# When each weight quarter of a seven-product group is loaded

## The chip, the cores and the metric

One core of a Trainium2 chip (trn2) runs the whole kernel. The metric is the device time of one execution in microseconds (us); the median of the runs is compared.

## What is computed

One layer of a bidirectional hybrid encoder on 512 tokens of width 1024: a half feed-forward network (SwiGLU, inner width 2816), a mixer (HGRN2 and RG-LRU heads), a second half feed-forward network, and a final norm. The change lies in the second feed-forward network, of which the reference computes

```python
def swiglu(h, w1, w3, w2):
    return (jax.nn.silu(h @ w1) * (h @ w3)) @ w2

h = modulate(rms_norm(x, ffn2_norm[l]), sh3, sc3)
x = x + 0.5 * g3[:, None, :] * swiglu(h, ffn2_w1[l], ffn2_w3[l], ffn2_w2[l])
```

All data are float32.

## The kernel before

Every float32 matmul is done as three float32r matmuls: a matrix is split into an upper part (a copy, by ScalarE) and a lower part (source less upper part, by VectorE), and upper x upper, upper x lower and lower x upper are summed in PSUM. Weights arrive by DMA in units of 128x1024 in the two halves of the tile `raw`; ScalarE writes `whi`, VectorE `wlo`, TensorE (PE) multiplies.

The up projection of the second network (`second_up`) handles the first 4 of 22 column blocks of w1 and w3 as such plain units (`up_step`). The other 18 column blocks are taken two at a time; two column blocks of w1 or of w3 are one group, so there are 18 groups: 9 pairs `j`, in each `s` = 0 (w1) and `s` = 1 (w3). A group is a 2x2 block product by a seven-product scheme (as Strassen's): instead of 8 products of quarter size, 7 products of sums of weight quarters with sums of token quarters ("token forms", tile `forms`, made once before the first group). Each product is 4 blocks of 3 matmuls of 128x256, so a group has 84 matmuls (lines 1879 to 1881).

How one group's weights are made:

- SyncE (queue SP, `load_group`) loads quarters 0 and 1 into `sraw_a[s]`, each twice (lines 422, 423), and quarter 2, the third, into `sraw_b[s]` (line 424). `sraw_a[0]` and the two `sraw_b` are tiles of their own, `sraw_a[1]` is the tile `raw`. The loads of a group wait until all four splits of the group two before it, the last in the same buffers, are done (line 435).
- GpSimd (POOL) waits for all three (line 505) and issues an accumulating DMA that adds quarter 3, the fourth, onto the two middle slots of `sraw_a[s]` (`add_fourth`, line 506). Then `long_sums` makes two more sums, `xs[0]` from slots of `sraw_a` (line 515) and `xs[1]` from `xs[0]` and `sraw_b` (line 517). Its order is sums of a group, fourth quarter of the next, sums of the next, and so on.
- ScalarE (`group_upper`, line 670) and VectorE (`group_lower`, line 1299) split the seven weight operands in four parts: parts 0 and 1 the four slots of `sraw_a` (into `whi`, `wlo`), part 2 the two sums `xs`, part 3 the third quarter (into `hix`, `lox`). Each of VectorE's splits counts up `slo_done`, four to a group.
- PE (`product`) runs products 0 to 6; products 0, 2, 4 and 6 wait for parts 0, 1, 2 and 3. ScalarE may begin part 0 of the next group after product 1 of the present one, part 1 after product 3, part 2 after product 5, part 3 after product 6.
- VectorE's order in one group (`group_phase`): parts 0 and 1 of the next group, the middle sums of the present one's products (`middle_sums`), part 2, `last_sums`, part 3, and for `s` = 1 the gated product.

Before the groups VectorE makes the lower parts of the four token forms (`form_lower`), two ahead of `up_step` 2 and two ahead of `up_step` 3. After the groups the down projection begins: SyncE loads its first two units into `raw` (line 439) when all splits are done (line 437), ScalarE and VectorE split them (lines 539 and 1061), PE goes on at line 1805.

Each engine takes its instructions in the order in which they are written; between engines there are only semaphores, and a `wait_ge` holds everything behind it on its engine.

Of the kernel before, what the change touches and what calls it, by code (L numbers as in the profile page):

```python
# [56 lines left out]
GROUPS = 2 * PAIRS  # L57
# [36 lines left out]
def build(nc, xt, wu, ws, wada, c_rows, vecs_in, bd_in, consts_in, out):  # L94
    with ExitStack() as ctx:
# [11 lines left out]
        def sem(name):  # L107
            return ctx.enter_context(nc.semaphore(name))
# [57 lines left out]
        sraw_b = (sraw_b0, sraw_b1)  # L166
# [64 lines left out]
        def cols(hf):  # L231

            return slice(hf * HT, hf * HT + HT)
# [58 lines left out]
        silu_done, gate_prod, ghi_done, glo_done = sem("silu_done"), sem("gate_prod"), sem("ghi_done"), sem("glo_done")  # L292
        half_done, x_part = sem("half_done"), sem("x_part")
        base_loaded = [sem(f"base_loaded{i}") for i in range(2)]
        sum_loaded = [sem(f"sum_loaded{i}") for i in range(2)]
        xs_done, shi_done, slo_done, prod_done = sem("xs_done"), sem("shi_done"), sem("slo_done"), sem("prod_done")
        p1_copied, evac_done, silu2_done, g2_done = sem("p1_copied"), sem("evac_done"), sem("silu2_done"), sem("g2_done")
# [51 lines left out]
        def quarter(j, s, q):  # L349

            if isinstance(j, int):
                return ws[8 * j + 4 * s + q]
            return ws[bass.ds(8 * j + (4 * s + q), 1)].rearrange("a p n -> p (a n)")

        def twice(ap):
            return ap.unsqueeze(1).broadcast_to([P, 2, T])
# [40 lines left out]
        @block.sync  # L397
        def _(sp_):
            sp_.dma_start(vecs[:], vecs_in).then_inc(vecs_loaded, 16)
            sp_.dma_start(ident[:], consts_in[:, 0:P]).then_inc(vecs_loaded, 16)  # L400
            for i in range(4):
                n = KD // 4
                sp_.dma_start(x[:, n * i:n * i + n, :], xt[n * P * i:n * P * i + n * P].rearrange("(d p) t -> p d t", p=P)
                              ).then_inc(x_loaded[i], 16)
            for q in range(BLOCKS):
                for i in range(4):
                    n = 4 * q + i
                    sp_.dma_start(early[:, q, 2 * i:2 * i + 2, :].rearrange("p k c -> p (k c)"), wada[n]
                                  ).then_inc(first_loaded[n], 16)
                if q < 2:  # L410
                    for u in range(2):
                        sp_.dma_start((raw, raw2)[q][:, u, :], wu[2 * q + u]
                                      ).then_inc((raw_loaded, extra_loaded)[q][u], 16)

            def unit_pair(j):
                for s in range(2):
                    sp_.wait_ge(lo_done, 2 * j + (s - 1))
                    sp_.dma_start(raw[:, s, :], wu[bass.ds(2 * j + s, 1)].rearrange("a p n -> p (a n)")
                                  ).then_inc(raw_loaded[s], 16)

            def load_group(j, s):
                for i in range(2):
                    sp_.dma_start(sraw_a[s][:, 2 * i:2 * i + 2, :], twice(quarter(j, s, i))).then_inc(base_loaded[s], 16)
                sp_.dma_start(sraw_b[s][:], quarter(j, s, 2)).then_inc(base_loaded[s], 16)

            with sp_.Fori(2, U_DOWN2 // 2 - 1) as j:
                unit_pair(j)
            load_group(0, 0)
            with sp_.Fori(U_DOWN2 // 2 - 1, U_DOWN2 // 2) as j:
                unit_pair(j)  # L430
            sp_.wait_ge(lo_done, U_DOWN2)
            load_group(0, 1)
            with sp_.Fori(1, PAIRS) as j:
                for s in range(2):
                    sp_.wait_ge(slo_done, 8 * j + (4 * s - 4))
                    load_group(j, s)
            sp_.wait_ge(slo_done, 4 * GROUPS)
            for u in (U_DOWN2, U_DOWN2 + 1):
                sp_.dma_start(raw[:, u % 2, :], wu[u]).then_inc(raw_loaded[u % 2], 16)
            with sp_.Fori(U_DOWN2 // 2 + 1, N_UNITS // 2) as j:  # L440
                unit_pair(j)
            for hf in range(2):
                for d in range(KD):
                    sp_.wait_ge(out_ready, KD * hf + d + 1)
                    sp_.dma_start(out[d * P:(d + 1) * P, cols(hf)], outt[:, d, cols(hf)]).then_inc(stored, 16)
            sp_.wait_ge(stored, 16 * 2 * KD)
# [3 lines left out]
        def _(pool):  # L450
# [51 lines left out]

            def add_fourth(j, s):

                pool.wait_ge(base_loaded[s], 48 * j + 48)
                pool.dma_start(sraw_a[s][:, 1:3, :], twice(quarter(j, s, 3)), accum_op=ALU.add
                               ).then_inc(sum_loaded[s], 16)

            def long_sums(j, s):

                if not (isinstance(j, int) and j == 0 and s == 0):
                    pool.wait_ge(slo_done, 8 * j + (4 * s - 1))
                pool.wait_ge(base_loaded[s], 48 * j + 48)
                pool.wait_ge(sum_loaded[s], 16 * j + 16)
                nc.gpsimd.tensor_tensor(xs[:, 0, :], sraw_a[s][:, 2, :], sraw_a[s][:, 0, :], ALU.add).then_inc(xs_done, 1)
                pool.wait_ge(xs_done, 4 * j + (2 * s + 1))
                nc.gpsimd.tensor_tensor(xs[:, 1, :], xs[:, 0, :], sraw_b[s][:], ALU.add).then_inc(xs_done, 1)

            add_fourth(0, 0)
            long_sums(0, 0)  # L520
            add_fourth(0, 1)
# [11 lines left out]
        def _(act):  # L533
# [119 lines left out]
            def group_upper(j, s, part):  # L653

                if isinstance(j, int) and j == 0 and s == 0:
                    if part < 2:
                        act.wait_ge(unit_used, U_DOWN2 - 1 + part)
                else:
                    act.wait_ge(prod_done, 14 * j + (7 * s - (5, 3, 1, 0)[part]))
                if part != 2:  # L660
                    act.wait_ge(base_loaded[s], 48 * j + 48)
                if part < 2:
                    act.wait_ge(sum_loaded[s], 16 * j + 16)
                    src, dst = sraw_a[s][:, 2 * part:2 * part + 2, :], hi4[:, 2 * part:2 * part + 2, :]
                elif part == 2:
                    act.wait_ge(xs_done, 4 * j + (2 * s + 2))
                    src, dst = xs[:], hix[:, 0:2, :]
                else:
                    src, dst = sraw_b[s][:], hix[:, 2, :]
                nc.scalar.activation(dst, src, ACT.Copy).then_inc(shi_done, 1)  # L670
# [386 lines left out]
        def _(dve):  # L1057
# [232 lines left out]
            def group_lower(j, s, part):  # L1290

                dve.wait_ge(shi_done, 8 * j + (4 * s + part + 1))
                if part < 2:
                    src, up, dst = (t[:, 2 * part:2 * part + 2, :] for t in (sraw_a[s], hi4, lo4))
                elif part == 2:
                    src, up, dst = xs[:], hix[:, 0:2, :], lox[:, 0:2, :]
                else:
                    src, up, dst = sraw_b[s][:], hix[:, 2, :], lox[:, 2, :]
                nc.vector.tensor_tensor(dst, src, up, ALU.subtract).then_inc(slo_done, 1)  # L1299
# [51 lines left out]
            def form_lower(i):  # L1351

                f, t = FORM_ORDER[i]
                dve.wait_ge(fhi_done, i + 1)
                nc.vector.tensor_tensor(forms[:, f - 1, 1, :], t32[:, t, :], forms[:, f - 1, 0, :], ALU.subtract
                                        ).then_inc(flo_done, 1)
# [19 lines left out]
            def second_up():  # L1376

                up_step(1, 0, 0, 0)
                dve.wait_ge(h32_done, KD)
                token_sum(0, h_right[:, 4:8, :], h_left[:, 4:8, :])  # L1380
                token_sum(1, h_right[:, 4:8, :], h_right[:, 0:4, :])
                up_step(1, 1, 1, 0)
                dve.wait_ge(t32_done, 1)
                token_sum(2, h_right[:, 0:4, :], token_form(0))
                dve.wait_ge(t32_done, 3)
                token_sum(3, h_left[:, 0:4, :], token_form(1))
                for f in range(2, PLAIN):
                    if f < 4:
                        form_lower(2 * f - 4)
                        form_lower(2 * f - 3)  # L1390
                    up_step(1, f, f % 2, f // 2)
                group_lower(0, 0, 2)
                group_lower(0, 0, 3)
                group_phase(0, 0)
                group_phase(0, 1)
                with dve.Fori(1, PAIRS - 1) as j:
                    group_phase(j, 0)
                    group_phase(j, 1)
                group_phase(PAIRS - 1, 0)
                group_phase(PAIRS - 1, 1, last=True)  # L1400
# [989 lines left out]
```

## Time and profile before

| | us |
|---|---|
| median of 3 runs | 1060.54 (1059.61 to 1061.08) |
| the profiled execution | 1062.33 |
| its span, first to last instruction | 1060.7 |
| TensorE busy | 1035.7 (98%) |
| VectorE, ScalarE, GpSimd busy | 663.3, 458.5, 144.5 |

Times in the rows are microseconds from the start of the span. A row of a timeline gives start, duration, engine, line, operation and operands; in brackets stands how long the engine had been idle before it and what it waited for. Runs of like instructions that follow each other are one row ("x2"). Matmuls overlap in their pipeline, so the step from one start to the next is what counts, not the duration of one. SPq is the SyncE queue that issues DMAs; a DMA's row is its issue, not its transfer.

### The profile page before, as it was taken

The numbers are of one execution on the slowest core, as the hardware profiler recorded it, in microseconds if no ns is written. First come the engines' busy times: TensorE is split into PE (matmuls) and PEld (weight loads), VectorE is DVE, ScalarE is ACT, GpSimd is POOL, SyncE is SP. The second block draws the span as 40 slices with busy tenths as digits, with TensorE's granted clock in tenths as the row PEclk, the third lists the DMA queues.
The fourth block names the chain that finished last, engine by engine and source line by source line (L and its number), as shares of the span: only waits on it lengthen the run. The fifth ranks groups of instructions, "written<-read, shape, count | busy, mean of one in ns | idle before, by whom it ended". The sixth has DMA issues, their size and how long they took to land.

```text
span 1060.7 us, 15637 instructions
## 1 busy us (share of the span) xinstructions
PE 1035.7 (98%) x5642; PEld 881.0 (83%) x5642; DVE 663.3 (63%) x913; ACT 458.5 (43%) x633; POOL 144.5 (14%) x136
## 2 busy tenths in 40 slices
PE   8999999999999999999999989999999999999997
PEld 6778888888888888787778868878999999988887
DVE  3557777743422337658999996477677777654333
ACT  4342222222322224577977972364444444433221
POOL 0101111100000100000100000202444443300100
PEclk8999999999999999999999999999999999999999
DMA  9648888822232224222111111234657576332222
GB/s 353 267 146 290 283 292 290 289 98 94 98 99 99 99 80 149 96 66 76 60 60 61 61 41 60 80 114 125 179 149 202 154 197 158 109 120 91 92 96 80
DMA packets 50826, 147.21 MB, mean 139 GB/s; under 512 B 4832, under 2 KB 7136, under 8 KB 50656
## 3 DMA queue, kind: packets, MB, share of 16 engines
q1 hardware_dynamic: 37376, 105.55, 28.7%
q0 software_dynamic: 13408, 41.10, 14.3%
q8 instruction: 27, 0.44, 0.2%
q14 instruction: 15, 0.12, 0.0%
HBM read 144.53 MB, written 2.10 MB: 138 GB/s over the span
## 4 chain that ended last, share of the span: by engine, by line
PE 72%; issue 9%; DMA 7%; DVE 7%; ACT 2%; SPq 1%; POOL 1%; DVEq 0%; POOLq 0%; ACTq 0%
PE psum L1805 20%; PE psum L1807 20%; PE psum L1806 19%; DMA raw<-ws 4%; DMA sraw_b<-ws 3%; PE psum L2194 2%; PE psum L1879 1%; PE psum L1881 1%; PE psum L1880 1%; DVE wlo L1061 1%; ACT whi L670 1%; PE psum L2046 1%; DVE wlo L1299 1%; PE psum L2133 1%; PE psum L2021 1%
## 5 line engine op out<-in xcount | busy, mean ns | idle before, releaser
L1061 DVE TENSOR_TENSOR wlo<-raw,whi 128x1024 fp32r<-128x1024 f32 x130 | 162.8, 1253 | 228.9 <-ACT whi L539 227.6
L539 ACT ACTIVATE whi<-raw 128x1024 fp32r<-128x1024 f32 x128 | 135.4, 1058 | 379.2 <-PE psum L1807 369.5
L1805 PE MATMUL psum<-hhi,whi 128*128 128x512 f32 x608 | 242.7, 399 | 3.0 <-DVE wlo L1061 1.6
L1807 PE MATMUL psum<-hhi,wlo 128*128 128x512 f32 x608 | 236.9, 390 | 0.0
L1806 PE MATMUL psum<-hlo,whi 128*128 128x512 f32 x608 | 236.8, 389 | 0.0
L1805 PE MATMUL psum<-ghi,whi 128*128 128x512 f32 (+2 forms) x384 | 143.4, 373 | 1.4 <-DVE wlo L1061 1.4
L1807 PE MATMUL psum<-ghi,wlo 128*128 128x512 f32 (+2 forms) x384 | 142.6, 371 | 0.0
L1806 PE MATMUL psum<-glo,whi 128*128 128x512 f32 (+2 forms) x384 | 142.6, 371 | 0.0
L1805 PEld LDWEIGHTS psum<-hhi,whi 128*128 128x128 f32 x608 | 114.2, 188 | 32.7 <-issue 4.0
L1807 PEld LDWEIGHTS psum<-hhi,wlo 128*128 128x128 f32 x608 | 114.1, 188 | 24.3
L1806 PEld LDWEIGHTS psum<-hlo,whi 128*128 128x128 f32 x608 | 114.2, 188 | 23.3 <-issue 1.2
L1805 PEld LDWEIGHTS psum<-ghi,whi 128*128 128x128 f32 x384 | 72.3, 188 | 14.0 <-DVE wlo L1061 1.6
L1806 PEld LDWEIGHTS psum<-glo,whi 128*128 128x128 f32 x384 | 72.3, 188 | 12.5
L1807 PEld LDWEIGHTS psum<-ghi,wlo 128*128 128x128 f32 x384 | 72.3, 188 | 12.6
L1076 DVE CUSTOM_DVE_ANT_0 ada<-ada,csr 128x1024 f32<-128x1024 f32 x56 | 66.2, 1219 | 0.0
L1879 PE MATMUL psum<-forms,whi 128*128 128x256 f32 x216 | 61.1, 283 | 0.0
L1880 PE MATMUL psum<-forms,whi 128*128 128x256 f32 x216 | 61.1, 283 | 0.0
L1881 PE MATMUL psum<-forms,wlo 128*128 128x256 f32 x216 | 61.1, 283 | 0.0
L456 POOL TENSOR_TENSOR sq<-sq 128x1024 f32<-128x1024 f32 x3 | 7.4, 2456 | 371.0 <-ACT sq L549 371.0
L1299 DVE TENSOR_TENSOR wlo<-sraw_a,whi 128x1024 fp32r<-128x1024 f32 x18 | 30.9, 1752 | 31.7 <-ACT whi L670 31.7
L2194 PEld LDWEIGHTS psum<-qk 128*128 128x128 f32 x272 | 35.3, 191 | 10.2 <-issue 5.8
L2194 PE MATMUL psum<-qk 128*128 128x128 f32 x272 | 37.1, 276 | 5.2 <-DVE qk L1598 3.1
(263 smaller groups left out, 1814.5 us busy)
## 6 DMA issues: line engine op xcount, KB each, us to landing
raw<-wu SPq DMA_DIRECT2D x132, 512.0 KB, 3.3
ada<-wada POOLq DMA_DIRECT2D x56, 512.0 KB, 4.9
sraw_a<-ws SPq DMA_DIRECT2D x18, 512.0 KB, 4.1
raw<-ws SPq DMA_DIRECT2D x18, 512.0 KB, 4.3
early<-wada SPq DMA_DIRECT2D x16, 512.0 KB, 15.5
sraw_b<-ws SPq DMA_DIRECT2D x18, 256.0 KB, 4.5
sraw_a<-ws POOLq DMA_DIRECT2D x9, 512.0 KB, 5.7
raw<-ws POOLq DMA_DIRECT2D x9, 512.0 KB, 5.7
```

Of the source, the lines that this page charges most:

```text
L539: nc.scalar.activation(whi[:, slot, :], raw[:, slot, :], ACT.Copy).then_inc(hi_done, 1)
L670: nc.scalar.activation(dst, src, ACT.Copy).then_inc(shi_done, 1)
L1061: nc.vector.tensor_tensor(wlo[:, slot, :], raw[:, slot, :], whi[:, slot, :], ALU.subtract).then_inc(lo_done, 1)
L1076: nc.vector.tensor_tensor_reduce(ada[:, k % 4, :], ada[:, k % 4, :], csr[:], 1.0, 0.0, ALU.mult, ALU.add, modt[:, k:k + 1]).then_inc(ada_a ...
L1299: nc.vector.tensor_tensor(dst, src, up, ALU.subtract).then_inc(slo_done, 1)
L1805: nc.tensor.matmul(dst, a, rhi, start=start, stop=False)
L1806: nc.tensor.matmul(dst, a, rlo, start=False, stop=False)
L1807: return nc.tensor.matmul(dst, b, rhi, start=False, stop=stop)
L1879: nc.tensor.matmul(dst, a, rhi, start=(k == 0 and i < 6), stop=False, skip_group_check=(i == 6))
L1880: nc.tensor.matmul(dst, a, rlo, start=False, stop=False, skip_group_check=(i == 6))
L1881: ins = nc.tensor.matmul(dst, b, rhi, start=False, stop=(k == KD // 2 - 1), skip_group_check=(i == 6))
L2194: ins = nc.tensor.matmul(dst[:, i * P:(i + 1) * P], k, q, start=True, stop=True)
```

## The change

The third quarter gets a semaphore of its own, `third_loaded`. SyncE asks for quarters 0 and 1 of a group once part 1 of the group two before it is split, and for the third quarter once part 3 is. GpSimd issues the fourth quarter when quarters 0 and 1 are there; it waits for the third between its two sums. ScalarE waits for the third only ahead of part 3. VectorE's part 1 waits in addition for GpSimd's first sum, which reads `sraw_a`, since part 1 now frees that buffer. The first units of the down projection are asked for two splits earlier. Apart from this, the four `form_lower` stand together behind `up_step` 2.

```diff
+        third_loaded = [sem(f"third_loaded{i}") for i in range(2)]
 ...
             def load_group(j, s):
+
+                if not (isinstance(j, int) and j == 0):
+                    sp_.wait_ge(slo_done, 8 * j + (4 * s - 6))
                 for i in range(2):
                     sp_.dma_start(sraw_a[s][:, 2 * i:2 * i + 2, :], twice(quarter(j, s, i))).then_inc(base_loaded[s], 16)
-                sp_.dma_start(sraw_b[s][:], quarter(j, s, 2)).then_inc(base_loaded[s], 16)
+                if not (isinstance(j, int) and j == 0):
+                    sp_.wait_ge(slo_done, 8 * j + (4 * s - 4))
+                sp_.dma_start(sraw_b[s][:], quarter(j, s, 2)).then_inc(third_loaded[s], 16)
 ...
                 for s in range(2):
-                    sp_.wait_ge(slo_done, 8 * j + (4 * s - 4))
                     load_group(j, s)
-            sp_.wait_ge(slo_done, 4 * GROUPS)
+            sp_.wait_ge(slo_done, 4 * GROUPS - 2)
 ...
             def add_fourth(j, s):
 
-                pool.wait_ge(base_loaded[s], 48 * j + 48)
+                pool.wait_ge(base_loaded[s], 32 * j + 32)
 ...
-                pool.wait_ge(base_loaded[s], 48 * j + 48)
                 pool.wait_ge(sum_loaded[s], 16 * j + 16)
                 nc.gpsimd.tensor_tensor(xs[:, 0, :], sraw_a[s][:, 2, :], sraw_a[s][:, 0, :], ALU.add).then_inc(xs_done, 1)
+                pool.wait_ge(third_loaded[s], 16 * j + 16)
                 pool.wait_ge(xs_done, 4 * j + (2 * s + 1))
 ...
-                if part != 2:
-                    act.wait_ge(base_loaded[s], 48 * j + 48)
+                if part == 3:
+                    act.wait_ge(third_loaded[s], 16 * j + 16)
 ...
                 dve.wait_ge(shi_done, 8 * j + (4 * s + part + 1))
+                if part == 1:
+                    dve.wait_ge(xs_done, 4 * j + (2 * s + 1))
 ...
                 for f in range(2, PLAIN):
-                    if f < 4:
-                        form_lower(2 * f - 4)
-                        form_lower(2 * f - 3)
                     up_step(1, f, f % 2, f // 2)
+                    if f == 2:
+                        for i in range(4):
+                            form_lower(i)
```

## Rows read from the trace of the kernel before

**Rows 1.** The page: the span, and part 1, engine TensorE.

```profile
span 1060.7 us, 15637 instructions
...
PE 1035.7 (98%) x5642; PEld 881.0 (83%) x5642; DVE 663.3 (63%) x913; ACT 458.5 (43%) x633; POOL 144.5 (14%) x136
```

**Rows 2.** Timeline of TensorE: a plain unit, groups' first and last matmuls, down projection.

```profile
728.10 0.50 PE L1805 MATMUL psum<-hhi,whi 128*128 128x512 f32 x1 [0.19 <-DVE wlo L1061]
...
739.11 0.28 PE L1879 MATMUL psum<-hhi,whi 128*128 128x256 f32 x1
...
781.06 0.39 PE L1879 MATMUL psum<-hhi,whi 128*128 128x256 f32 x1 [1.48 <-DVE wlo L1299]
...
925.24 0.28 PE L1880 MATMUL psum<-hlo,hix 128*128 128x256 f32 x1
925.36 0.28 PE L1881 MATMUL psum<-hhi,lox 128*128 128x256 f32 x1
927.07 0.50 PE L1805 MATMUL psum<-ghi,whi 128*128 128x512 f32 x1 [1.44 <-DVE wlo L1061]
```

**Rows 3.** Timeline of GpSimd, and the landing times of line 506's DMAs.

```profile
745.22 2.19 POOL L517 TENSOR_TENSOR xs<-xs,sraw_b 128x512 f32<-128x512 f32 x1
...
756.29 1.29 POOL L515 TENSOR_TENSOR xs<-sraw_a 128x512 f32<-128x512 f32 x1 [4.55 <-DMA sraw_a<-ws]
...
772.57 1.20 POOL L506 DMA_DIRECT2D sraw_a<-ws  x1 [2.28 <-DMA sraw_b<-ws]
778.63 1.28 POOL L515 TENSOR_TENSOR xs<-sraw_a 128x512 f32<-128x512 f32 x1 [4.87 <-DMA sraw_a<-ws]
779.99 2.15 POOL L517 TENSOR_TENSOR xs<-xs,sraw_b 128x512 f32<-128x512 f32 x1
783.10 1.20 POOL L506 DMA_DIRECT2D raw<-ws  x1 [0.96 <-DMA sraw_b<-ws]
789.08 1.30 POOL L515 TENSOR_TENSOR xs<-raw 128x512 f32<-128x512 f32 x1 [4.77 <-DMA raw<-ws]
...
842.14 2.15 POOL L517 TENSOR_TENSOR xs<-xs,sraw_b 128x512 f32<-128x512 f32 x1
844.75 1.20 POOL L506 DMA_DIRECT2D raw<-ws  x1 [0.47 <-issue]
...
912.86 1.30 POOL L515 TENSOR_TENSOR xs<-raw 128x512 f32<-128x512 f32 x1 [4.56 <-DMA raw<-ws]
...
DMA to landing us min/median/max: 5.3/5.7/6.3
```

**Rows 4.** The page, part 6: the third quarters; last figure us from issue to landing.

```profile
sraw_b<-ws SPq DMA_DIRECT2D x18, 256.0 KB, 4.5
```

**Rows 5.** Timelines of VectorE and GpSimd around the third plain unit.

```profile
724.80 2.16 POOL L517 TENSOR_TENSOR xs<-xs,sraw_b 128x512 f32<-128x512 f32 x1
...
725.73 2.31 DVE L1061 TENSOR_TENSOR wlo<-raw,whi 128x1024 fp32r<-128x1024 f32 x1
```

**Rows 6.** Timelines of VectorE, SyncE and ScalarE at the end of the groups.

```profile
913.89 3.59 DVE L1299 TENSOR_TENSOR wlo<-raw,whi 128x1024 fp32r<-128x1024 f32 x2 [2.31 <-ACT whi L670]
...
921.22 0.83 SPq L439 DMA_DIRECT2D raw<-wu  x2
...
924.70 1.06 ACT L539 ACTIVATE whi<-raw 128x1024 fp32r<-128x1024 f32 x1 [2.95 <-PE psum L1881]
```

**Rows 7.** DMA rate, GB/s in slices of 0.25 us, from issues at 744.14 (SyncE), 772.57 (GpSimd).

```profile
GB/s 0 0 0 0 25 8 147 336 360 393 410 393 410 401 418 385 401 402 418 270 66 0 0 0 0 0 0 0 0 0 0 66 0 66 74 131 180 139 197 139
...
GB/s 0 0 0 0 0 0 0 0 33 49 66 90 188 205 229 180 213 205 205 205 229 303 410 393 369 369 328 385 369 385 434 410 393 352 188 107 25 25 0 0
```

**Rows 8.** Timelines of VectorE and SyncE at the boundary of rows 3.

```profile
774.41 0.68 DVE L1299 TENSOR_TENSOR lox<-sraw_b,hix 128x512 fp32r<-128x512 f32 x1
775.26 0.96 SPq L423 DMA_DIRECT2D raw<-ws  x2
...
779.67 3.56 DVE L1299 TENSOR_TENSOR wlo<-sraw_a,whi 128x1024 fp32r<-128x1024 f32 x2 [4.58 <-ACT whi L670]
```

## The prediction

> **What bounds the kernel now.** I read the page first, then TensorE's own timeline through the stage of the seven-product groups, then GpSimd's, VectorE's and SyncE's timelines at one group boundary, and last the DMA activity around single loads. The page says that TensorE (PE) is busy for 98% of a 1060.7 us span [rows 1]. So the change can only win what PE loses inside the touched stage. The 18 groups of 84 matmuls run from 739.11 to 925.36, one start every 0.12 us when nothing is waited for [rows 2]. That is 186.25 us against 1511 x 0.12 = 181.32: 4.93 us are lost at group boundaries (1.48 us of idle before 781.06 is the largest, and VectorE's split of the first two weight quarters ends it). A group without a wait takes 84 x 0.12 = 10.08 us. Next, the first matmul of the second down projection starts 1.71 us after the last product's, 1.6 more than the usual step, of which 1.44 is shown as idle behind VectorE [rows 2]. Ahead of the stage, PE idles 0.19 us at 728.10 and its first matmul takes 0.50 [rows 2]; with the slow start I put this at 0.3. Everything that can be won is 4.9 + 1.6 + 0.3 = 6.8 us, 0.64%.
>
> **Who makes the groups late.** GpSimd runs one serial loop per group: sum (L515), sum (L517), issue the fourth quarter's accumulating DMA of the next group (L506), wait for it, sum again. At one boundary: 778.63 first sum, 779.99 + 2.15 = 782.14 second sum done, 783.10 issue, 789.08 next first sum [rows 3]. This loop's period over 15 groups is (912.86 - 756.29) / 15 = 10.44 us [rows 3], more than PE's 10.08. Of the 10.44, the two sums are 3.51. The fourth quarter takes about 5.8 from its issue to the next sum (landing 5.7 in the median, 5.3 to 6.3; 5.98 and 6.06 at this boundary). The rest, about 1.1, is GpSimd waiting to issue, because the third quarter of that buffer has not landed; where nothing is waited for, the step from sum to issue is 0.47 (842.14 + 2.15 to 844.75) [rows 3]. PE starts a group 2.43 us after GpSimd's first sum for it (778.63 to 781.06) [rows 2, 3]. As a test of this reading: GpSimd's sum for group 2 starts 756.29 - (739.11 + 10.08) = 7.10 us into group 1; it may slip to 10.08 - 2.43 = 7.65 before PE stands; 15 slips of 0.36 make 5.4; 7.10 + 5.4 - 7.65 = 4.85, against the 4.93 lost.
>
> **The change, part by part.** (1) SyncE loads quarters 0 and 1 once VectorE's second split (part 1) is done, not after its fourth (part 3): some 3.7 us earlier (917.48 against 921.22 at the last group [rows 6]). Each load then has two waits on SyncE. Behind the first stand this buffer's third quarter and all later loads, behind the last the two first weight units of the down projection; the counts rise in the order in which VectorE makes them, so no load is overtaken. (2) GpSimd no longer waits for the third quarter before it issues the fourth. This takes out the 1.1 us down to 0.47, so the loop becomes 3.51 + 0.47 + D = 3.98 + D, where D is issue to next sum. With D = 5.8 it is 9.78, below PE's 10.08. Quarters 0 and 1 are there by then: they are asked for about 4.8 after a first sum, at worst wait for a fourth whose data ends 9.3 after it, take 2.6 and some 0.6 to land, which is 12.5, against the issue at 9.8 + 4.0 = 13.8. (3) GpSimd waits for the third quarter between its sums instead. Behind that wait stands the next fourth quarter. The third is asked for when part 3 is done, in the first half of a group, and lands 4.5 us later in the median [rows 4]; its reader comes about a group after, so I cost it at nothing. Were it late, each us would be a us of the loop, bounded by the 1.1 that the same load costs now. (4) VectorE's part 1 waits for GpSimd's first sum. That sum takes 1.3 and starts with the split of part 0, which ends later; middle sums and part 2 are queued behind it. Cost nothing, at most the 0.1 by which sum and split could miss each other. (5) Moving four splits of the token forms behind VectorE's work for the third plain unit: VectorE's weight split at 725.73 took 2.31, ending 1.08 after GpSimd's sum (724.80 + 2.16 = 726.96) [rows 5]. The forms no longer stand ahead of it, but that sum may still hold it until just about when PE wants it, so of 0.3 I take 0.2 to 0.3. The forms now keep VectorE busy after that unit, but their first reader is the first group's second product, 12 x 0.12 = 1.44 us after 739.11 and some 12 us after 728.10, so I cost their move at nothing; were VectorE late there, PE would stand by as much. (6) At the end, raw units may load after part 1 of the last group (913.89 + 3.59 = 917.48) rather than at 921.22 [rows 6], 3.6 us earlier. ScalarE, idle 2.95 us before 924.70 [rows 6], then starts about 3 us sooner, and VectorE's split is ready before PE's last product: the 1.6 us go. Nothing stands in for them, since PE's own products end last.
>
> **What the loads now collide with.** This is the open term. Alone, two quarters and a third stream at about 400 GB/s (0.52 MB each, 1.3 us), their data rising 1.0 to 1.5 us after SyncE's issue [rows 7]. A fourth quarter's data rises 2.0 us after its issue and runs to 5.25, near 205 GB/s once up [rows 7]. Today a load issued 2.7 us behind a fourth quarter (775.26 against 772.57) gets no data through until that one is done, at 5.25: first come, first served, on the same engines [rows 7, 8]. Now order them after the change. The fourth is issued 0.47 after GpSimd's second sum ends, data at +2.5. VectorE's second split ends 1.09 after that same sum (779.67 + 3.56 = 783.23 against 782.14), because it stands still beside it [rows 3, 8]; SyncE issues 0.17 later (774.41 + 0.68 = 775.09 to 775.26) [rows 8], data at +1.26 + 1.0 to 1.5 = +2.3 to 2.8. A dead heat, in every group as long as GpSimd's loop sets the pace, and at its head: group 2's fourth would be issued at 745.22 + 2.19 + 0.47 = 747.88 [rows 3], as the second buffer's early load arrives. If the fourth goes first, D stays 5.8. If one quarter slips ahead, D grows by 1.3 less about 0.6 that the fourth loses in its slow rise anyway: D = 6.5. If both do, by 2.6 less 0.6: D = 7.8.
>
> The rows show a later transfer waiting for the whole earlier one. The Trainium skill, "DMA: Bandwidth & Descriptors", section "Queues, rings and completion order", says that each DMA engine goes round-robin between queues and changes only after a whole packet, some 9 to 17 descriptors. By that rule one quarter, but not the second, would pass ahead of the fourth, the middle case; no row here has a plain load ahead of a fourth quarter, so the trace neither confirms nor refutes it.
>
> **The sum.** PE's loss in the groups is the start plus 15 slips less the slack: (D - 1.31) + 15 x (3.98 + D - 10.08) - 7.65 = 16 D - 100.5, never below 0 (D - 1.31 is 747.88 + D less 749.19). It is 0 up to D = 6.28, equals today's 4.9 at 6.59, and each further 0.1 us costs 1.6. I take D = 6.5, the middle of the three: the heat is even, its first entrant by the figures above is one quarter (+2.3 against +2.5), and the second quarter, half a microsecond later, comes behind the fourth. Loss 3.5, so 1.4 won. With 1.6 and 0.3: 3.3 us. The profiled execution, 1062.3 us with 1.6 outside its span, is 1.8 above the median of the runs, 1060.5; taken from either, the difference is the same, and the prediction is for the median: 1060.5 - 3.3 = 1057.2. A D of 6.3 to 6.7 gives 0.3 to 6.7 of loss, so 1053.9 to 1060.4 for this case.
>
> **The rivals.** *The fourth always goes first.* D stays near 5.8, GpSimd gains 0.3 on PE in each group, and once it is ahead, part 1 is held by PE's fourth product, the load falls well behind the fourth and the heat is over. All 4.9 go: 1060.5 - 6.8 = 1053.7. For it: every row in which the two meet today has the fourth in front. Against: today the load is asked for much later.
>
> *The loads go first, and it is slower.* Place: the DMA engines, when quarters 0 and 1 are asked for within about 0.3 us of the fourth. It decides from D = 6.7, where 16 x 6.7 - 100.5 = 6.7 eats all that can be won. At D = 7.0 the loss is 11.5: 1060.5 + 6.6 - 1.9 = 1065.2; with both quarters ahead in all groups 24.3: 1078. For it: the loop has no slack once D passes 6.1, and being late keeps the heat alive. Against: the second quarter is issued half a microsecond after the first (0.96 for the two [rows 8]), when the fourth is already queued.
>
> *No net effect.* The loop keeps its 10.44 and the end is held by something else, such as ScalarE's copy of the first sums: within 1 us of 1060.5.
>
> **How the numbers follow.** One quarter ahead 0.42, fourth first 0.35, loads first 0.15, no effect 0.08. About 0.2% (2.1 us) is what a measurement of this kernel can tell from no change. Below 1058.4 lie the fourth-first case and some 6 in 10 of the middle one: 0.35 + 0.25 = 0.60. Above 1062.6 lie loads first and a thin edge of the middle case: 0.18. The rest, 0.22, is no change. Range 1053.0 to 1066.0: the fourth-first case whole, the middle one whole, and the slower one to just above D = 7.0.
>
> **What would show it.** Right: PE's step from the last product to the down projection falls from 1.71 to about 0.2, and GpSimd's wait before L506 is near 0.47 throughout. The deciding row is GpSimd's issue-to-next-sum: 5.8 with group spacing 10.08 is the first rival, 6.5 with spacing near 10.5 in the later groups the forecast, above 6.7 the slower one. A GpSimd wait between its two sums would refute part (3), and a VectorE wait for the sum before part 1 would refute part (4).

## The result, and the profile after

The changed kernel takes 1052.66 us (median of 4 runs, 1052.61 to 1053.07) against 1060.36 us of the kernel before (4 runs, 1059.61 to 1061.08): a ratio of 0.9928, 95% interval 0.9915 to 0.9940, that is 6.4 to 9.0 us less. The forecast was 1057.2 with a range of 1053.0 to 1066.0: the direction is right, and the time lies 0.34 us below the range, next to the 1053.7 of the first rival, the fourth quarter always going first.

TensorE's timeline of after, at the boundary that lost 1.48 us before and at the end of the stage [rows 2]; columns are start, duration, engine, line, operation, operands:

```profile
736.48 0.28 PE L1886 MATMUL psum<-hhi,whi 128*128 128x256 f32 x1
...
776.67 0.28 PE L1888 MATMUL psum<-hhi,lox 128*128 128x256 f32 x1
776.79 0.28 PE L1886 MATMUL psum<-hhi,whi 128*128 128x256 f32 x1
...
917.79 0.28 PE L1888 MATMUL psum<-hhi,lox 128*128 128x256 f32 x1
917.91 0.40 PE L1812 MATMUL psum<-ghi,whi 128*128 128x512 f32 x1
```

From the last matmul of one group to the first of the next it is 0.12 us (776.67 to 776.79), and the stage takes 917.79 - 736.48 = 181.31 us, which is 1511 x 0.12 = 181.32: none of the 4.9 us lost at group boundaries is left. The step to the down projection is 0.12 us, where it was 1.71.

GpSimd's timeline of after, over three turns of its loop and at one late one, which answers [rows 3]; in brackets the idle time before a row and what ended it:

```profile
751.89 2.15 POOL L522 TENSOR_TENSOR xs<-xs,sraw_b 128x512 f32<-128x512 f32 x1
755.04 1.20 POOL L511 DMA_DIRECT2D raw<-ws  x1 [1.00 <-DMA raw<-ws]
763.80 1.29 POOL L519 TENSOR_TENSOR xs<-raw 128x512 f32<-128x512 f32 x1 [7.56 <-DMA raw<-ws]
765.16 2.16 POOL L522 TENSOR_TENSOR xs<-xs,sraw_b 128x512 f32<-128x512 f32 x1
767.27 1.19 POOL L511 DMA_DIRECT2D sraw_a<-ws  x1
773.48 1.29 POOL L519 TENSOR_TENSOR xs<-sraw_a 128x512 f32<-128x512 f32 x1 [5.02 <-DMA sraw_a<-ws]
774.86 2.16 POOL L522 TENSOR_TENSOR xs<-xs,sraw_b 128x512 f32<-128x512 f32 x1
776.96 1.20 POOL L511 DMA_DIRECT2D raw<-ws  x1
...
878.93 1.28 POOL L519 TENSOR_TENSOR xs<-raw 128x512 f32<-128x512 f32 x1 [5.92 <-DVE lox L1306]
```

VectorE's row for the second split of one of these turns, and SyncE's queue of after at the three, the loads of quarters 0 and 1:

```profile
764.83 3.58 DVE L1306 TENSOR_TENSOR wlo<-raw,whi 128x1024 fp32r<-128x1024 f32 x2 [4.39 <-ACT whi L675]
```

```profile
755.29 0.95 SPq L427 DMA_DIRECT2D sraw_a<-ws  x2
...
768.58 0.94 SPq L427 DMA_DIRECT2D raw<-ws  x2
...
778.27 0.94 SPq L427 DMA_DIRECT2D sraw_a<-ws  x2
```

Two numbers per turn decide the case; I call them the lead and D. The lead is how long the fourth quarter is issued on GpSimd before the early load of the other buffer is issued on SyncE; D is the time from the fourth's issue to the next first sum, as in the prediction. At 767.27 the lead is 768.58 - 767.27 = 1.31 and D = 773.48 - 767.27 = 6.21; at 776.96 the lead is 1.31 again. Of the nine turns from 744 to 830, seven have a lead of 1.31 to 1.33 and one 1.22, with D from 5.4 to 6.2. Once, at 755.04, GpSimd had to wait 1.00 for quarters 0 and 1, the lead was 0.25, and D was 8.76. The slack at the head of the stage covered that one. While GpSimd sets its own pace a turn takes 8.9 to 9.9 us, below TensorE's 10.08, so it gains on TensorE; from about 850 on it waits for VectorE to release the tile of the sums (the row at 878.93) and turns at TensorE's pace: four turns of 10.07 to 10.09 and a last one of 9.99.

Not all of the difference between the two traces is the change. The windows view of the first 40 us, before and then after (columns: stretch, its length, then busy time and count of PE, PEld, DVE, ACT, POOL; granted clock, DMA share, GB/s):

```profile
0.00:40.00 40.00, 35.91 (x223) 26.72 (x224) 18.59 (x35) 15.64 (x23) 2.60 (x9) 0.91 0.89 338
```

```profile
0.00:40.00 40.00, 35.27 (x232) 26.32 (x232) 20.55 (x37) 17.44 (x25) 2.34 (x8) 1.00 0.90 346
```

In that execution of before the granted clock was 0.91 in the mean there, because it stood at the lower of its two levels, 1.2 GHz, for a while (0.51 from 14.40 to 21.30, against 1.00 in after); up to then the two were alike, TensorE busy for 5.93 and 5.95 us from 7.60 to 14.40. So TensorE is some 2.1 us late by the time the touched stage comes near. From there on after gains 0.5 us up to the first group (of which 0.3 at the fourth plain unit), 4.94 in the groups (186.25 less 181.31) and 1.59 at the down projection (1.71 less 0.12): 7.0 us, which agrees with the 7.7 of the medians within its interval.

### The profile page after: what moved, and what is told of

It reads as the page before. It is cut to its first block, busy times and chain, and to the rows that moved or that the text cites. A ratio compares the mean times of both kernels' runs of the same rounds, so it can differ in the third digit from the quotient of the medians.

```text
span 1051.4 us, 15642 instructions
## 1 busy us (share of the span) xinstructions
PE 1030.4 (98%) x5642; PEld 878.6 (84%) x5642; DVE 659.8 (63%) x913; ACT 462.1 (44%) x633; POOL 139.3 (13%) x136
## 4 chain that ended last, share of the span: by engine, by line
PE 86%; issue 6%; DVE 4%; DMA 2%; SPq 1%; ACT 1%; POOL 0%; DVEq 0%; ACTq 0%; POOLq 0%
PE psum L1812 20%; PE psum L1814 20%; PE psum L1813 20%; PE psum L1888 6%; PE psum L1887 6%; PE psum L1886 6%; PE psum L2201 2%; DMA early<-wada 2%; PE psum L2140 1%; PE psum L2142 1%; PE psum L2141 1%; PE psum L2215 1%; PE psum L2169 1%; PE psum L2002 1%; SPq L409 0%
## 5 line engine op out<-in xcount | busy, mean ns | idle before, releaser
L1886 PEld LDWEIGHTS psum<-forms,whi 128*128 128x128 f32 x216 | 41.5, 192 | 0.0
```

Of the source, the lines that this page charges most:

```text
L1886: nc.tensor.matmul(dst, a, rhi, start=(k == 0 and i < 6), stop=False, skip_group_check=(i == 6))
```

## The experiments

Two questions stood after the result. The first is which part of the change pays; the expectations of the first two experiments call it theory A that the fourth no longer waits for the third quarter, and theory B that quarters 0 and 1 are asked for earlier. The second is whether the lead matters. **Order of arrival**: whichever of the two transfers gets to the DMA engines first is served first; the change wins because GpSimd issues the fourth at once after its second sum, 1.3 us ahead of the load, and an issue later by some tenths would lose the gain and more. **No contention**: the lead doesn't matter, and the gain is the loop made shorter by the wait for the third quarter that went.

**The separate third semaphore without the early load.** Quarters 0 and 1 are asked for after part 3 again, together with the third; all else is as in the changed kernel.

```diff
-                    sp_.wait_ge(slo_done, 8 * j + (4 * s - 6))
+                    sp_.wait_ge(slo_done, 8 * j + (4 * s - 4))
 ...
-                if not (isinstance(j, int) and j == 0):
-                    sp_.wait_ge(slo_done, 8 * j + (4 * s - 4))
                 sp_.dma_start(sraw_b[s][:], quarter(j, s, 2)).then_inc(third_loaded[s], 16)
```

> The changed kernel with one part undone: all three loads of a group again wait for part 3 of the group two before, so quarters 0 and 1 are asked for no earlier than in the kernel before; the third quarter keeps its own semaphore and GpSimd issues the fourth without it. Theory A (GpSimd's loop is shortened because it no longer waits for the third quarter, which lands last of the three): GpSimd's wait before the fourth falls from 1.1 us to about 0.5, the loop to 3.5 + 0.5 + 5.8 = 9.8 us, below TensorE's 10.08; TensorE loses 0 to 1.5 us at group boundaries, median 1053 to 1054.5. Theory B (asking for quarters 0 and 1 earlier is what counts): the loop stays near 10.4, 4 to 5 us are lost at the boundaries, median 1056.5 to 1058.

Measured: 1053.8 us (4 runs, 1053.1 to 1054.86), ratio to before 0.9946 (0.9929 to 0.9963). GpSimd's timeline of this kernel at one turn:

```profile
775.84 2.15 POOL L520 TENSOR_TENSOR xs<-xs,sraw_b 128x512 f32<-128x512 f32 x1
778.12 1.20 POOL L509 DMA_DIRECT2D raw<-ws  x1
784.00 1.29 POOL L517 TENSOR_TENSOR xs<-raw 128x512 f32<-128x512 f32 x1 [4.67 <-DMA raw<-ws]
```

The second sum ends at 777.99 and the fourth is issued 0.13 later; D = 5.88. Over the stage that step is -0.06 to 2.3, the loop runs at about TensorE's pace (10.11 us a turn from 753.81 to 905.52), and 0.83 us is lost at boundaries. This is theory A. So nearly the whole gain in the groups comes from the fourth no longer waiting for the third. What the early load adds is these 0.83 us in the traces; the two ratios' intervals overlap, so the times alone don't show it.

**The early load without the separate wait.** The fourth waits for the third quarter again.

```diff
                 pool.wait_ge(base_loaded[s], 32 * j + 32)
+                pool.wait_ge(third_loaded[s], 16 * j + 16)
```

> The changed kernel with one wait added: GpSimd waits for the third quarter, too, before it issues the fourth. Theory A (that wait is what the change takes out): the loop is back near 10.4 us, median 1056.5 to 1058. Theory B (early loads count): the third quarter, asked for 3.7 us after the first two and 3.6 us from issue to landing, is there before the second sum ends in nearly every group, the wait is met without a stop, no boundary loses time, median within 1 us of the changed kernel's 1052.7.

Measured: 1066.34 us (4 runs, 1062.69 to 1067.68), ratio 1.0051 (1.0032 to 1.0069): slower than before, and beyond what either theory said. 13.0 us are lost at group boundaries. SyncE's queue, then GpSimd's timeline of this kernel:

```profile
771.34 0.94 SPq L427 DMA_DIRECT2D raw<-ws  x2
...
785.23 0.94 SPq L427 DMA_DIRECT2D sraw_a<-ws  x2
```

```profile
771.88 1.20 POOL L512 DMA_DIRECT2D sraw_a<-ws  x1 [1.81 <-DMA sraw_b<-ws]
780.49 1.26 POOL L520 TENSOR_TENSOR xs<-sraw_a 128x512 f32<-128x512 f32 x1 [7.40 <-DMA sraw_a<-ws]
783.92 1.19 POOL L512 DMA_DIRECT2D raw<-ws  x1
789.60 1.54 POOL L520 TENSOR_TENSOR xs<-raw 128x512 f32<-128x512 f32 x1 [4.48 <-DMA raw<-ws]
```

At 771.88 the wait for the third has put the fourth 0.54 behind the early load, and D is 8.61. At 783.92 the third was there, the lead is 1.31, and D is 5.68. The two kinds alternate through nearly the whole stage: leads of -0.54 to 0.95 give D of 7.4 to 9.6, leads of 1.25 to 1.31 give 5.6 to 6.1. One kernel shows both prices. The dear turns are those that fill `sraw_a[0]` and the cheap ones those that fill `raw`, but the buffer isn't the cause: in after both have leads of 1.31 and the cheap D, and with the fill of 256 columns below both have 1.05 and a D of 6.8 to 7.4. In five of the seven dear turns the fourth was even issued first, by 0.15 to 0.95, so what counts is how far it is ahead. "No contention" has no place for that.

**The end alone**: the kernel before, with the last wait two splits earlier and VectorE's added wait in part 1, which that needs.

```diff
+                if part == 1:
+                    dve.wait_ge(xs_done, 4 * j + (2 * s + 1))
 ...
-            sp_.wait_ge(slo_done, 4 * GROUPS)
+            sp_.wait_ge(slo_done, 4 * GROUPS - 2)
```

> The kernel before with only the end changed: the first two units of the down projection are asked for after part 1 of the last group (and part 1 waits for GpSimd's first sum, as in the change). The step from the last product to the down projection falls from 1.71 us to 0.2 and nothing else moves: median 1.6 us less, 1058.7. If something else holds the down projection, the step stays and the median is within 0.5 us of 1060.4.

Measured: 1058.53 us (10 runs, 1056.41 to 1061.41), ratio 0.9988 (0.9978 to 0.9999). TensorE's timeline of this kernel, last product and first matmul of the down projection:

```profile
923.01 0.28 PE L1883 MATMUL psum<-hhi,lox 128*128 128x256 f32 x1
923.13 0.40 PE L1807 MATMUL psum<-ghi,whi 128*128 128x512 f32 x1
```

The step from the last product to the down projection falls to 0.12, from 1.71 in the trace of before and 1.17 in that of the forms alone (923.44 to 924.61), which leaves the end as it was: so this edit takes it out, and the step itself differs by half a microsecond from one execution to another. The groups lose 5.7 us, against 4.9 in the trace of before and 5.5 in that of the forms alone, so VectorE's added wait costs nothing that can be told from that spread.

**The forms alone**: the kernel before, with the four `form_lower` behind `up_step` 2, as in the diff of the change.

> The kernel before with only the four splits of the token forms moved behind the third plain unit. The step before TensorE's first matmul of the fourth plain unit, 0.58 us at 728.10, falls to the usual 0.23: 0.3 us less. If GpSimd's sum still holds VectorE's split, it falls to 0.4 or stays.

Measured: one run of 1059.9 us, beside 1059.79 for before. TensorE's timelines at the fourth plain unit, this kernel first, then the one with the end alone, where the forms stand as in before:

```profile
725.51 0.39 PE L1807 MATMUL psum<-hhi,wlo 128*128 128x512 f32 x1
725.74 0.39 PE L1805 MATMUL psum<-hhi,whi 128*128 128x512 f32 x1
```

```profile
724.93 0.39 PE L1809 MATMUL psum<-hhi,wlo 128*128 128x512 f32 x1
725.16 0.39 PE L1807 MATMUL psum<-hhi,whi 128*128 128x512 f32 x1
```

The step into the unit is 0.23, the usual one, in both, moved forms or not. So this run doesn't show that the order of the forms took away the 0.3 us at 728.10 [rows 2]; what did is open.

**A later fourth.** The last three put a GpSimd fill of an unused tile ahead of the fourth, which issues it later and leaves the data, the loads and all waits as they are. The tile's width sets how much later; nothing of the computation is left out.

```diff
             def add_fourth(j, s):
+                if not (isinstance(j, int) and j == 0):
+                    nc.gpsimd.memset(tmp[:, 0, 0:256], 0.0)
```

The first fills 32 columns, the second 256, as shown, the third the whole tile, 1024.

> The changed kernel with a GpSimd memset of 32 columns between the second sum and the issue of the fourth quarter (from the first loop round on): the issue comes a little later, perhaps 0.1 us, after the sum. In the changed kernel SyncE's load is issued 1.31 us behind the fourth. Theory (the order of arrival at the DMA engines decides, and the fourth wins because its issue follows the sum at once): a lag of 1.2 still wins, issue to next sum 5.4 to 6.2 us, no loss at the boundaries, 1052 to 1054 us. Rival (the lag does not matter, the gain is the loop's 0.5 us alone): the same here.

> The same with a memset of 256 columns, perhaps 0.3 to 0.6 us, so the load's lag behind the fourth falls to 0.7 to 1.0 us, near the 0.79 that the prediction worked with. Theory: the loads overtake as long as GpSimd's loop sets the pace, issue to next sum is 7.5 to 9 us, the loop 12 us or more in those groups, 10 to 30 us lost at the boundaries: 1063 to 1083 us. Prediction's middle case at that lag: 6.5 us, 1057. Rival (lag does not matter): 5.8 us, loop 3.5 + 0.5 + 5.8 = 9.8, nothing lost: 1053.

> The same with a memset of 1024 columns, perhaps 1 to 2 us: the load is issued with or ahead of the fourth. Theory: both quarters go first in every group of the loop's pace, issue to next sum 8 to 9.5 us, 1070 to 1100 us. Rival (lag does not matter): the loop is 3.5 + 1 to 2 + 5.8 = 10.3 to 11.3, 0 to 15 us lost: 1053 to 1068 us.

Measured: 1052.55 us (one run); 1060.63 us (10 runs, 1058.75 to 1063.32; ratio to before 1.0011, 0.9999 to 1.0022); 1098.4 us (one run). GpSimd's timelines of the three, 32 columns first:

```profile
776.87 0.12 POOL L511 MEMSET tmp<- 128x32 f32 x1
776.93 1.20 POOL L513 DMA_DIRECT2D raw<-ws  x1
782.75 1.35 POOL L521 TENSOR_TENSOR xs<-raw 128x512 f32<-128x512 f32 x1 [4.61 <-DMA raw<-ws]
```

```profile
775.56 2.15 POOL L524 TENSOR_TENSOR xs<-xs,sraw_b 128x512 f32<-128x512 f32 x1
777.66 0.31 POOL L511 MEMSET tmp<- 128x256 f32 x1
777.92 1.20 POOL L513 DMA_DIRECT2D raw<-ws  x1
784.84 1.29 POOL L521 TENSOR_TENSOR xs<-raw 128x512 f32<-128x512 f32 x1 [5.73 <-DMA raw<-ws]
...
907.27 1.20 POOL L513 DMA_DIRECT2D raw<-ws  x1
912.85 1.40 POOL L521 TENSOR_TENSOR xs<-raw 128x512 f32<-128x512 f32 x1 [4.38 <-DMA raw<-ws]
```

```profile
784.34 0.95 POOL L511 MEMSET tmp<- 128x1024 f32 x1
785.24 1.20 POOL L513 DMA_DIRECT2D raw<-ws  x1
794.25 1.26 POOL L521 TENSOR_TENSOR xs<-raw 128x512 f32<-128x512 f32 x1 [7.81 <-DMA raw<-ws]
```

SyncE's rows for the load behind each of these fourths:

```profile
778.18 0.94 SPq L427 DMA_DIRECT2D sraw_a<-ws  x2
```

```profile
778.97 0.94 SPq L427 DMA_DIRECT2D sraw_a<-ws  x2
```

```profile
785.66 0.94 SPq L427 DMA_DIRECT2D sraw_a<-ws  x2
```

Leads are 1.25, 1.05 and 0.42, and D is 5.82, 6.92 and 9.01. With 256 columns the lead is 1.05 or 1.06 in nearly every turn, D has a mean of 7.1, and the loop takes 3.51 + 0.20 + 7.1 = 10.8, more than 10.08; 8.2 us are lost at boundaries. The last fourth of that kernel, at 907.27, has no load behind it, and its D is 5.58: the extra 1.5 us is the load, not the fill. So 0.25 us of delay on an engine that is busy 14% of the span [rows 1] costs 8 us, the whole gain. "No contention", for which the second kernel's loop would be 0.25 longer than after's mean turn of 9.45 (763.80 to 829.97) and still below 10.08, falls. "Order of arrival" holds in kind; its number for this kernel, 1063 to 1083, was too high.

What the two transfers do to each other stands in the traces' counts of DMA packets by queue: q0 carries what GpSimd issued, q1 what SyncE issued; columns are packets, MB and share of the time of 16 engines. In after, from the issue of the fourth at 776.96 to its last data (lead 1.31):

```profile
q0 software_dynamic: 272, 0.52, 58.4%
q1 hardware_dynamic: 49, 0.10, 5.4%
```

With 256 columns, the two microseconds from 782 to 784 in the middle of the fourth issued at 777.92 (lead 1.05):

```profile
q0 software_dynamic: 125, 0.26, 68.9%
q1 hardware_dynamic: 126, 0.26, 38.8%
```

With 1024 columns, from the issue of the fourth at 785.24 until its first data at 789.36 (lead 0.42):

```profile
q1 hardware_dynamic: 263, 0.52, 59.8%
```

At a lead of 1.31 the fourth moves its 0.52 MB almost alone. At 1.05 its data still starts first, 1.9 us after the fourth's issue against 3.5 for the load's, but from then on the two run side by side, 0.26 MB each in 2 us or 130 GB/s, where a fourth alone reaches about 205 [rows 7]. At 0.42 the load has moved 0.52 MB, as much as one quarter, before the fourth's first data, and goes on beside it. So it is not a matter of first or last: between the two ends lies a stretch of leads in which both share the engines.

With 1024 columns the step at nine of the 17 group boundaries is 2.9 to 3.3 us, and the windows view shows what else comes with that (same columns as above; first 256 columns, then 1024):

```profile
737.00:918.00 181.00, 175.78 (x1442) 173.34 (x1441) 133.63 (x153) 78.94 (x106) 81.29 (x66) 1.00 0.63 164
```

```profile
737.00:918.00 181.00, 154.10 (x1188) 151.46 (x1187) 109.63 (x126) 66.14 (x90) 76.75 (x56) 0.94 0.54 141
```

The granted clock fell to 0.94 in the mean: behind some of these stops it stands at the lower level, 1.2 GHz (0.50 from 771.40 to 774.40, behind a step of 3.03), so a part of the 46 us may be the clock and not the wait. How the two share them was not separated; GpSimd's turns, each ended by its DMA and 12.95 us in the mean from 754.94 to 949.18, make 15 x (12.95 - 10.08) = 43 by themselves.

## Why the prediction was wrong in size

**What bounds the kernel, and what could be won: right.** The three places named, 4.9 + 1.6 + 0.3 = 6.8 us, are the three places where after is faster (4.94, 1.59 and 0.5 by the traces, 7.0 us in all), and nothing came in their stead.

**Part (2), the step that failed.** The prediction left 0.47 us between second sum and issue, from the pair 842.14 + 2.15 to 844.75 [rows 3], tagged "issue". I read this as a fixed cost of issuing. It is not: in after the fourth is issued 0.05 us *before* the profile's end of the second sum (765.16 + 2.16 = 767.32 against 767.27; the same at 776.96). In before that wait had only just ended. SyncE's row for the third quarter in question, and its time from issue to landing (the last figure of the DMA view from 838 to 845):

```profile
839.22 0.34 SPq L424 DMA_DIRECT2D sraw_b<-ws  x1
sraw_b<-ws SPq DMA_DIRECT2D x1, 256.0 KB, 4.9
```

It landed at about 844.1, 0.2 before the sum ended, and the issue at 844.75 came 0.6 after that landing, as it does at 772.57 and 783.10 [rows 3], whose third quarters landed at 771.9 (765.93 + 6.0) and 782.5 (776.41 + 6.1). By the landing times in the trace this distance is 0.63 to 0.67 in 15 of the 16 turns from 750 on, and 1.35 in the other. So the step is the time that follows a landing, which an engine whose wait has long been met doesn't pay. The smallest step of a stage in which every turn waited was taken for one without a wait. The forecast went on from there to D = 6.5 and 3.5 us lost in the groups; in after D is 5.8 in the mean of the turns with a lead of 1.2 and more that set the pace, and nothing is lost.

Part (2) also took quarters 0 and 1 to be there when the fourth is to be issued. They were not always: GpSimd waited 1.00, 0.60 and 0.85 us for them at 755.04, 833.23 and 842.93. The first came out of the slack at the head of the stage, and at the other two GpSimd was ahead of TensorE by then, so it cost no time.

**The dead heat, which hung on it.** With 0.47 the fourth was to be issued 0.79 ahead of the load (1.26 after the sum, less 0.47), and the outcome open. With -0.05 the lead is 1.31. The load's side of the heat was right: VectorE's split does end 1.1 us after the second sum (764.83 + 3.58 = 768.41 against 767.32), and SyncE issues 0.2 later, at 768.58. How the two arrive decides, as the prediction said. But D was mis-sized for the lead it assumed: I took 6.5 as the middle of three outcomes, and the runs show 7.1 in the mean at a lead of 1.05 and 7.4 to 8.0 at 0.86 to 0.97. The 0.6 that a fourth was to lose less when a quarter passes ahead isn't to be seen in them. So at the predicted lead of 0.79 the case would not have been 1057.2 but nearer the second rival, slower than before. Two errors with opposite signs, of which the first took the second out of play.

**The rule on queues.** The prediction cited the Trainium skill, "DMA: Bandwidth & Descriptors", section "Queues, rings and completion order", on each DMA engine going round-robin between queues, and worked out from it that one quarter and not two would pass ahead. Where both queues have data, the trace agrees with taking turns: 125 and 126 packets in the two microseconds shown. But that is not one quarter passing ahead: against a D of 5.8 without contention, D grows by 1.3 us at a lead of 1.05, while 0.36 to 0.47 MB of the load move beside the fourth, and by 1.6 to 3.8 at leads of 0.97 and less, at the far end more than the 2.6 of two quarters [rows 7]. And at leads of 1.22 to 1.33 no turns are taken until the fourth is in its last microsecond or so: the load's first data comes 3.1 to 4.0 us after its issue, where it takes 1.0 with nothing in its way. Only there, and in the rows of before, does the prediction's "first come, first served" hold. Why a load held back at a lead of 1.22 is let in at 1.06 no run here shows.

**The first rival.** Its value, 1053.7, was 1 us from the result and its mechanism is the one that happened: the fourth first, GpSimd gaining on TensorE (0.6 us a turn rather than the 0.3 assumed, since the 0.47 went too), and leads of 2.5 to 4.3 once it is ahead. The low end was put 0.7 under it, which is less than the uncertainty of the comparison (1.3 us either way); with the middle case taken for the likelier one, that put the result outside.

**Parts (1), (3), (4), (6): right.** Later loads were not delayed by SyncE's second wait: the early load at 768.58 still follows its split by 0.2. GpSimd's second sum starts 0.07 to 0.14 after the first ends in after, with no wait for the third between them. VectorE's added wait showed no cost, in the kernel with the end alone too. The end gave 1.6 by the traces.

**Part (5): not shown.** The step at the fourth plain unit is 0.23 in all kernels run, with the forms moved and without; only the profiled execution of before has it longer.

**Two small slips** of the prediction carried no weight: part (6) has 3.6 us for the 3.74 of part (1), and the low end of the middle case is 1054.0 by its own sum, not 1053.9.

**What the parts are worth.** The third's own semaphore, with the end and the forms, gives 1053.8; the early load adds at most about 0.8 us to that, and without the own semaphore it makes the kernel 0.5% slower than before. The lead at which it costs more than it brings is between 0.06 and 0.25 us away (1.31 less 1.25 and 1.06).

## What to carry to other kernels

When two engines issue transfers that meet on the DMA engines, work out each one's issue from its own releaser, and check for every step in that sum whether its wait had long been met or had only just ended: the two differ by half a microsecond here, and that decided between a gain and a loss. Here an early prefetch was safe only as far as it stayed well behind the transfer that the critical loop waits for, and being second was not enough; test that by delaying that transfer by a few tenths. A separate semaphore for the piece that is needed last brought nearly all here that the earlier load was meant to bring.

## What the runs showed of the hardware

The time of an accumulating GpSimd DMA of 0.5 MB depends on the lead over two plain loads from SyncE's queue, and not smoothly: where the DMA ended the wait, D was 5.3 to 6.4 at leads of 1.22 and more (but for two turns of the kernel without the early load, 7.1 at 2.67 and 6.7 at 3.95), 6.8 to 7.4 at 1.05 to 1.06, 7.4 to 8.0 at 0.86 to 0.97, and 8.4 to 9.6 at 0.43 and less. A fifth of a microsecond, from 1.25 to 1.05, adds 1.1 us in the turns shown.

GpSimd issues a DMA 0.63 to 0.67 us after the landing that it waited for, in nearly every turn of the kernel before; where the landing is older, it issues 0.05 to 0.06 before the recorded end of its last sum.
